# Spread of 1/rms through fp32r high and low diagonals, and squares of the second norms summed into columns

**Profile.** How to read it: one execution, slowest core, us unless ns; L and a number is a source line. 1 busy time by engine, 2 the same in 40 slices (tenths; PEclk the granted TensorE clock), 3 DMA queues, 4 the chain that set the end, 5 groups by cost and what they waited for, 6 DMA issues and landing times.

```text
span 2314.2 us, 30782 instructions
## 1 busy us (share of the span) xinstructions
PE 2173.4 (94%) x11724; PEld 1737.4 (75%) x11724; DVE 1444.1 (62%) x2661; ACT 1019.6 (44%) x1544; POOL 622.0 (27%) x293
## 2 busy tenths in 40 slices
PE   4999999899999999989999989999989998989997
PEld 2777658688888888866667768888867866778886
DVE  3575854389864798766676455415443258379998
ACT  3433752352321333225357254324333257358886
POOL 1231002322232223332410334444443424210001
PEclk8999999799999999988999989999989999999999
DMA  7421112223333233322320113233222323359996
GB/s 265 155 95 61 37 65 91 78 66 117 118 104 125 92 110 123 109 92 77 126 75 1 55 55 100 92 100 97 94 82 83 99 76 74 122 220 410 369 365 263
DMA packets 81758, 285.74 MB, mean 123 GB/s; under 512 B 10665, under 2 KB 13130, under 8 KB 80780
## 3 DMA queue, kind: packets, MB, share of 16 engines
q1 hardware_dynamic: 74768, 259.26, 32.7%
q0 software_dynamic: 3168, 13.68, 1.5%
q10 hardware_dynamic: 3676, 10.84, 1.4%
HBM read 277.96 MB, written 9.48 MB: 124 GB/s over the span
## 4 chain that ended last, share of the span: by engine, by line
PE 75%; DVE 13%; ACT 4%; POOL 2%; issue 2%; DVEq 2%; DMA 2%; SPq 1%; ACTq 0%; POOLq 0%
PE ps L743 32%; PE ps L812 13%; PE ps L1495 5%; DVE ps L2472 4%; PE ps L788 3%; PE ps L1513 3%; PE ps L1105 2%; PE ps L1121 2%; PE ps L1358 2%; PE ps L1054 2%; POOL x L668 1%; PE ps L1162 1%; DVE mlo L2770 1%; PE ps L879 1%; PE ps L871 1%
## 5 line engine op out<-in xcount | busy, mean ns | idle before, releaser
L662 POOL TENSOR_TENSOR wlo<-wraw,whi 128x1024 fp32r<-128x1024 f32 x208 | 505.6, 2433 | 1089.6 <-ACT whi L1536 1089.4
L743 PE MATMUL ps<-hhi,whi 128*128 128x512 f32 x1616 | 586.6, 363 | 6.4 <-POOL wlo L662 5.2
L743 PE MATMUL ps<-hlo,whi 128*128 128x512 f32 x1616 | 580.1, 359 | 0.0
L743 PE MATMUL ps<-hhi,wlo 128*128 128x512 f32 x1616 | 577.2, 357 | 0.0
L1536 ACT ACTIVATE whi<-wraw 128x1024 fp32r<-128x1024 f32 x208 | 219.5, 1056 | 414.0 <-DMA wraw<-in_w_all 162.6
L743 PEld LDWEIGHTS ps<-hhi,whi 128*128 128x128 f32 x1616 | 304.5, 188 | 76.4 <-issue 26.7
L743 PEld LDWEIGHTS ps<-hhi,wlo 128*128 128x128 f32 x1616 | 303.6, 188 | 47.1
L743 PEld LDWEIGHTS ps<-hlo,whi 128*128 128x128 f32 x1616 | 304.5, 188 | 45.1 <-issue 1.0
L2472 DVE CUSTOM_DVE_ANT_0 ps<-wraw,crow,mod 128x256 f32<-128x256 f32 x384 | 240.0, 686 | 13.7 <-issue 4.6
L2770 DVE TENSOR_TENSOR mlo<-mraw,mhi 128x1024 fp32r<-128x1024 f32 x168 | 198.6, 1220 | 6.1 <-ACT mhi L2006 5.1
L812 PE MATMUL ps<-alo,whi 128*128 128x512 f32 (+1 forms) x528 | 188.0, 356 | 0.0
(11 more groups left out here) (375 smaller groups left out, 3491.4 us busy)
## 6 DMA issues: line engine op xcount, KB each, us to landing
wraw<-in_w_all SPq DMA_DIRECT2D x288, 512.0 KB, 3.6
mraw<-in_w_moe SPq DMA_DIRECT2D x168, 512.0 KB, 6.0
mraw_b<-in_w_mod SPq DMA_DIRECT2D x10, 512.0 KB, 15.4
slot_rows<-in_slot_rows ACTq DMA_DIRECT2D x1, 3612.0 KB, 17.8
xs<-slot_rows POOLq DMA_DIRECT2D x7, 516.0 KB, 7.0
mraw_a<-in_w_mod SPq DMA_DIRECT2D x6, 512.0 KB, 10.8
x<-in_xT SPq DMA_DIRECT2D x1, 2048.0 KB, 9.8
fl<-in_four ACTq DMA_DIRECT2D x2, 1024.0 KB, 5.6
```

Source lines behind the costliest of these rows:

```text
L662: pool.tensor_tensor(wlo[:, slot, :], wraw[:, AT_W[n] % RING, :], whi[:, slot, :].bitcast(F32), ALU.subtract).then_inc(lo_split, 1)
L743: m = pe.matmul(ps[:, bank + b, 0:w], a, r[:, c0:c0 + w], start=k == 0 and q == 0, stop=k == KT - 1 and q == 2)
```

**Old kernel.**

| | us |
|---|---|
| time, median of 3 (lowest, highest) | 2317.45 (2311.76, 2321.17) |
| the profiled execution's own time | 2316.0 |
| its span | 2314.2 |
| TensorE busy (PE) | 2173.4 (94%) |
| VectorE busy (DVE) | 1444.1 (62%) |
| ScalarE busy (ACT) | 1019.6 (44%) |
| GpSimd busy (POOL) | 622.0 (27%) |
| mean granted TensorE clock | 0.966 of full |

**Task.**

```python
def rmsnorm(x, g):
    xf = x.astype(jnp.float32)
    y = xf * lax.rsqrt(jnp.mean(xf * xf, axis=-1, keepdims=True) + NORM_EPS)
    return (y * g.astype(jnp.float32)).astype(x.dtype)

def first_block(...):
    for i in range(DEPTH):              # DEPTH = 2
        hx = rmsnorm(x, g_pre_mix[i]) * (1.0 + sc1) + sh1
        ...                             # attention, Fourier, Hyena; w_out
        x = x + ga1 * rmsnorm(mix_x, g_post_mix[i])
        fx = rmsnorm(x, g_pre_ffn[i]) * (1.0 + sc2) + sh2
        yx = conv_ffn(fx, w_up[i], w_ffn_conv[i], b_ffn_conv[i], w_down[i])
        x = x + ga2 * rmsnorm(yx, g_post_ffn[i])
        ...                             # the same for the context, but not in the last layer
```

**Modification.**

`squares` no longer calls `square` and `turn_squares`: for each of the eight tiles it takes every group of 128 tokens of `nsq` as weights and one column of `ones` as moving data, and adds into one PSUM column a group. The copy to `nrow` and the turn go away for three norms; the norm ahead of the second block keeps them. In all nine norms VectorE splits 1/rms into a high part (fp32r) and a low part, and writes the high diagonals and the last two low ones; ScalarE writes the other low ones. `spread` multiplies high and low diagonals by `ones` in fp32r, one pass each, instead of one fp32 product.

```diff
...
@@ -831,13 +835,17 @@
                 pe.matmul(ps[:, bank, 0:P], ident[:, :], ident[:, :], start=True, stop=True)
 
         def squares(key, width):
+
             for k in range(KT):
-                square(key, width, k, 2)
-            turn_squares(key, width)
+                pe.wait_ge(sem("sq_ready"), KT * sq_nth(key) + k + 1)
+                for tt in range(width // P):
+                    m = pe.matmul(ps[:, 2, tt:tt + 1], nsq[:, k % 2, tt * P:tt * P + P], ones[:, 0:1],
+                                  start=k == 0 and tt == 0, stop=k == KT - 1 and tt == width // P - 1)
+                m.then_inc(sem("sq_used"), 1)
 
         def square(key, width, k, bank):
             w, parts = token_parts(width)
-            pe.wait_ge(sem("sq_ready"), (KT + 1) * sq_nth(key) + k + 1)
+            pe.wait_ge(sem("sq_ready"), KT * sq_nth(key) + k + 1)
             for c, t0 in enumerate(parts):
                 m = pe.matmul(ps[32 * c:32 * c + 32, bank, 0:w], ones[:, 0:32], nsq[:, k % 2, t0:t0 + w],
                               start=k == 0, stop=k == KT - 1)
...
@@ -845,7 +853,7 @@
 
         def turn_squares(key, width):
             w, _ = token_parts(width)
-            pe.wait_ge(sem("sq_ready"), (KT + 1) * sq_nth(key) + KT + 1)
+            pe.wait_ge(sem("sq_ready"), KT * sq_nth(key) + KT + 1)
             for tt in range(width // P):
                 c, t0 = tt * P // w, tt * P % w
                 m = pe.matmul(ps[:, 7, SUMS + tt:SUMS + tt + 1], nrow[:, t0:t0 + P], ident[:, 32 * c:32 * c + 1],
...
@@ -861,15 +869,22 @@
 
         def spread(key, width):
 
-            rd = rdiag[:, :, :].rearrange("p t n -> p (t n)")
-            half = width // 2
-            for z in range(2):
-                pe.wait_ge(sem("rdiag_ready"), 2 * nth(key) + z + 1)
-                for c0, w, b in segs[width]:
-                    a, e = max(c0, z * half), min(c0 + w, z * half + half)
-                    if a < e:
-                        m = pe.matmul(ps[:, 6 + b, a - c0:e - c0], ones[:, :], rd[:, a:e], start=True, stop=True)
-            m.then_inc(sem("r_ready"), 1)
+            hi, lo = rdhi[:, :, :].rearrange("p t n -> p (t n)"), rdlo[:, :, :].rearrange("p t n -> p (t n)")
+            cut = width - 2 * P
+            if width == T:
+                pe.wait_ge(sem("rdiag_ready"), 4 * nth(key) + 2)
+                pe.matmul(ps[:, 6, :], ones_r[:, :], hi[:, 0:TX], start=True, stop=False)
+                pe.wait_ge(sem("rdiag_ready"), 4 * nth(key) + 3)
+                pe.matmul(ps[:, 7, 0:TC], ones_r[:, :], hi[:, TX:T], start=True, stop=False)
+                pe.wait_ge(sem("rdiag_ready"), 4 * nth(key) + 4)
+                pe.matmul(ps[:, 7, 0:TC], ones_r[:, :], lo[:, TX:T], start=False, stop=True)
+            else:
+                pe.wait_ge(sem("rdiag_ready"), 4 * nth(key) + 3)
+                pe.matmul(ps[:, 6, :], ones_r[:, :], hi[:, 0:TX], start=True, stop=False)
+                pe.wait_ge(sem("rdiag_ready"), 4 * nth(key) + 4)
+                pe.matmul(ps[:, 6, cut:TX], ones_r[:, :], lo[:, cut:TX], start=False, stop=False)
+            pe.wait_ge(sem("rlow_ready"), nth(key) + 1)
+            pe.matmul(ps[:, 6, 0:cut], ones_r[:, :], lo[:, 0:cut], start=False, stop=True).then_inc(sem("r_ready"), 1)
 
         def mod_sums(src, q, bank, last, done):
 
...
@@ -1535,29 +1549,33 @@
                     act.wait_ge(slab_done, n - 2)
                 act.activation(whi[:, n % RING, :], wraw[:, AT_W[n] % RING, :], ACT.Copy).then_inc(hi_split, 1)
 
-        def rms(key, width):
-            act.activation(rcol[:, 0:width // P], ps[:, 7, SUMS:SUMS + width // P], ACT.Sqrt, bias=eps_c, scale=1.0 / D)\
-               .then_inc(sem("std_ready"), 1)
+        def rms(key, width, sums):
+            act.activation(rcol[:, 0:width // P], sums, ACT.Sqrt, bias=eps_c, scale=1.0 / D).then_inc(sem("std_ready"), 1)
+
+        def low_diagonal(key, width):
+
+            act.wait_ge(sem("rdiag_ready"), 4 * nth(key) + 1)
+            for tt in range(width // P - 2):
+                m = act.activation(rdlo[:, tt, :], ident[:, :], ACT.Copy, scale=rlo[:, tt:tt + 1])
+            m.then_inc(sem("rlow_ready"), 1)
 
         def norm_stats(key, width, post):
             for k, b in enumerate((0, 1, 2, 3, 5, 4, 6, 7)):
                 act.wait_ge(*added(post, b))
                 if k >= 2:
-                    act.wait_ge(sem("sq_used"), (KT + 1) * sq_nth(key) + k - 1)
+                    act.wait_ge(sem("sq_used"), KT * sq_nth(key) + k - 1)
                 act.activation(nsq[:, k % 2, 0:width], x[:, b, 0:width], ACT.Square)\
                    .then_inc(sem("sq_ready"), 1)
-            act.wait_ge(sem("sq_used"), (KT + 1) * sq_nth(key) + KT)
-            w, _ = token_parts(width)
-            act.activation(nrow[:, 0:w], ps[:, 2, 0:w], ACT.Copy).then_inc(sem("sq_ready"), 1)
-            act.wait_ge(sem("sq_used"), (KT + 1) * sq_nth(key) + KT + 1)
-            rms(key, width)
+            act.wait_ge(sem("sq_used"), KT * sq_nth(key) + KT)
+            rms(key, width, ps[:, 2, 0:width // P])
+            low_diagonal(key, width)
 
         def load_sqrt():
             act.activation(consts[:, 15:16], zero_c, ACT.Sqrt)
 
         def summed_rms(key, width):
             act.wait_ge(sem("ysum_used"), sum_nth(key) + 1)
-            rms(key, width)
+            rms(key, width, ps[:, 7, SUMS:SUMS + width // P])
 
         def unnormed(key, width, ready, before, gain, bank):
 
...
@@ -1565,15 +1583,16 @@
                 act.wait_ge(ready, before + k + 1)
                 act.activation(hhi[:, k, 0:width], x[:, k, 0:width], ACT.Copy, scale=gain(k)).then_inc(sem("full_ready"), 1)
                 if k >= 2:
-                    act.wait_ge(sem("sq_used"), (KT + 1) * sq_nth(key) + k - 1)
+                    act.wait_ge(sem("sq_used"), KT * sq_nth(key) + k - 1)
                 act.activation(nsq[:, k % 2, 0:width], x[:, k, 0:width], ACT.Square).then_inc(sem("sq_ready"), 1)
-            act.wait_ge(sem("sq_used"), (KT + 1) * sq_nth(key) + KT)
+            act.wait_ge(sem("sq_used"), KT * sq_nth(key) + KT)
             w, _ = token_parts(width)
             act.activation(nrow[:, 0:w], ps[:, bank, 0:w], ACT.Copy).then_inc(sem("sq_ready"), 1)
             split(B2_SLAB + RING)
-            act.wait_ge(sem("sq_used"), (KT + 1) * sq_nth(key) + KT + 1)
-            rms(key, width)
+            act.wait_ge(sem("sq_used"), KT * sq_nth(key) + KT + 1)
+            rms(key, width, ps[:, 7, SUMS:SUMS + width // P])
             split(B2_SLAB + RING + 1)
+            low_diagonal(key, width)
 
         def norm_apply(key, width, afn, bfn, between=None):
             for k in range(KT):
...
@@ -1859,6 +1879,7 @@
                     rows(OUT_G + q, 6 + q)
             summed_rms((L, "postmix"), W)
             split(S0 + IN_T + OUT_T - 1 + RING)
+            low_diagonal((L, "postmix"), W)
             norm_stats((L, "preffn"), W, (L, "postmix"))
             norm_apply((L, "preffn"), W, *mods(L, 2, 3))
 
...
@@ -1908,6 +1929,7 @@
                 split(F0 + CHUNKS * FFN_SLABS + z)
             summed_rms((L, "postffn"), W)
             split(F0 + CHUNKS * FFN_SLABS + RING - 1)
+            low_diagonal((L, "postffn"), W)
 
 
         unnormed((2, "premix"), TX, sem("x_ready"), 5 * post_nth((1, "postffn")),
...
@@ -2078,11 +2100,20 @@
             n = width // P
             dve.reciprocal(rcol[:, 0:n], rcol[:, 0:n])
             dve.drain()
-            for z in range(2):
-                t0, h = z * n // 2, n // 2
-                dve.tensor_tensor(rdiag[:, t0:t0 + h, :], ident[:, :].unsqueeze(1).to_broadcast([P, h, P]),
-                                  rcol[:, t0:t0 + h].unsqueeze(2).to_broadcast([P, h, P]), ALU.mult)\
+            dve.tensor_copy(rhi[:, 0:n], rcol[:, 0:n])
+            dve.drain()
+            dve.tensor_tensor(rlo[:, 0:n], rcol[:, 0:n], rhi[:, 0:n].bitcast(F32), ALU.subtract)\
+               .then_inc(sem("rdiag_ready"), 1)
+
+            def diagonal(dst, col, t0, h):
+                dve.tensor_tensor(dst[:, t0:t0 + h, :], ident[:, :].unsqueeze(1).to_broadcast([P, h, P]),
+                                  col[:, t0:t0 + h].unsqueeze(2).to_broadcast([P, h, P]), ALU.mult)\
                    .then_inc(sem("rdiag_ready"), 1)
+
+            diagonal(rdhi, rhi[:, :].bitcast(F32), 0, n - 2)
+            diagonal(rdhi, rhi[:, :].bitcast(F32), n - 2, 2)
+            dve.drain()
+            diagonal(rdlo, rlo, n - 2, 2)
             dve.wait_ge(sem("r_ready"), nth(key) + 1)
 
         def add_squares(k, before, width):
```

More of the change, by code:

```diff
@@ L190, in program @@
     ident = sb("ident", [P, P], place(P * 4))
-    ones = sb("ones", [P, P], place(P * 4))
+    ones_r = sb("ones_r", [P, P], place(P * 4), F32R)
+    ones = ones_r[:, :].bitcast(F32)
     headones_o = place(P * 4)
@@ L204, in program @@
     rcol = sb("rcol", [P, T // P], place(T // P * 4))
+    rhi = sb("rhi", [P, T // P], place(T // P * 4), F32R)
```

(10 more changed lines are left out.)

**After the run.** Run time went up by 1.0%.

| | before | after |
|---|---|---|
| time, median (lowest, highest), us | 2318.11 (2311.76, 2321.17), 5 runs | 2340.35 (2338.85, 2344.72), 5 runs |
| ratio to before, 95% interval | | 1.0101 (1.0089 to 1.0114) |
| span of the profiled execution, us | 2314.2 | 2337.1 |
| mean granted TensorE clock | 0.966 | 0.959 |
| TensorE busy (PE), us | 2173.4 | 2192.5 |

The kernel became 1% slower. The busy times of VectorE and ScalarE rose by 14.6 and 7.7 us. The chain of waits of the kernel after shows the norm ahead of layer 1 (columns: start us, us, engine, what; here and in the other chains the short `issue` lines between the rest are left out). Its first lines answer to the squares of the earlier trace rows, and its last four to the spread of the earlier trace rows; the turn of the earlier trace rows is gone.

A forecast was written before the change was run, and what follows sets the result against it. Around the three second norms TensorE alone was taken to set the order. From 2317.45 us, 22 more for the squares and 1.4 back for the wide spreads gave 2338 us, range 2318 to 2346.

The forecast's parts named there:

- The squares become TensorE's own pace, at half clock: Three second norms: twelve one-column instructions per wide tile hide at full clock (1.50 us), set the pace at half (2.72).
- The size of it: Three second norms at half clock: about 9 us more in layer 0, 7.5 ahead of layer 1, 5.2 in layer 1.
- The clock does not hold under one-column sums: Square stages expected at half clock, as such sums let it fall to 0.81 in 31 to 32 us, TensorE busy.
- The strongest way to the other side: Square stages: unbroken TensorE work lifts the clock early, 1.5 us a tile, 2314 us in all; no separate chance given.
- The wide spreads gain 0.7 us each: Two wide norms: spread falls from 2.93 to about 1.3 us in fp32r, less preparation; 0.7 us credited to each.
- The post norms gain nothing: Post norms: no gain, as VectorE's diagonals meet GpSimd's weight split there; two took 4.45 us.

**Why the prediction was right.**

The prediction was 2338 us, the time 2340.35, and the main cause is the one it named: the squares as one-column sums keep TensorE busy at half clock for 20.7, 20.7 and 13.8 us in the three second norms, and make these stages 18.5 us longer. Its steps, one by one:

- **The squares become TensorE's own pace, at half clock: right.** The forecast said that twelve instructions with one moving column per wide tile hide behind the arrival of x at full clock and set the pace at half. In all three stages the granted clock stood at 0.50, with TensorE busy 20.64 of 20.70 us in the wide ones and 13.81 of 13.90 in the narrow one. The new squares alone, with the old spread, took 2338.81 us against 2317.84. With the squares rounded to fp32r, one pass and six instructions a wide tile, the slow clock stayed and the kernel took 2320.70.
- **The size of it: 22 us forecast, 18.5 in the traces** (8.1, 6.4 and 4.0, against 9, 7.5 and 5.2). The row used for the price was the turn, twelve instructions in 2.72 us with their start and end in it. In an unbroken row one costs 0.215 us, so a tile takes 2.58 us, and eight take 20.7 where 21.8 were forecast. Part of the forecast for layer 0 rests on chance: in the profiled execution of the kernel before the turn of the squares ran at full clock there, 1.50 us, and in layer 1 at half, 2.72. With the new spread and the old squares it was the other way round, 2.72 in layer 0 and 1.51 in layer 1.
- **The clock does not hold under one-column sums: right as far as the runs go.** At the start of the kernel after, 2 us into such sums, the clock fell to 0.70 between 30 and 31 us, with TensorE busy throughout. With nine fp32 products of 128x128 put ahead of each square stage and four behind each of its first seven tiles the kernel took 2369.52 us against 2317.84 before; in its first stage the first tile ran at 0.94 of full and took 1.52 us, the next one 2.56 at 0.50, and TensorE was never idle between (though for 1.01 us ahead of the first tile). The strongest way to the other side, that unbroken work lifts the clock early, did not come about in any of the three stages, nor with those products in them. The squares of before, with 256 moving columns, did see the clock rise once: in layer 0 it was 0.88 between 451 and 453 us, with TensorE busy 1.47 of 2.00. The Trainium skill, page "TensorE: Matmul & The Clock Gate", section "What's actually happening", says that the gate goes by how busy TensorE has been recently. In this case's trace the clock does not follow busy time: 20.64 busy of 20.70 us stayed at 0.50 from end to end, and here the measurement decides.
- **The wide spreads gain 0.7 us each: 0.61 measured.** The product fell from 2.94 us to about 1.9 in the chain, not to 1.3, and copy, subtraction and further diagonals took part of it back.
- **The post norms gain nothing: this step missed.** They lost 6.2 us in the chain: 1.55, 2.51, 1.87 and 0.31. The forecast saw that VectorE's diagonals meet GpSimd's weight split, but took the meeting for the same as before. Before, in layer 1, VectorE's two diagonals were done just as the split began; the new copy, subtraction and third diagonal reach into it and wait it out. The timeline of the kernel after, layer 1 `postmix`:

```profile
1354.19 0.17 DVE L2103 CAST rhi<-rcol 128x4 fp32r<-128x4 f32 x1
1354.43 0.16 DVE L2105 TENSOR_TENSOR rlo<-rcol,rhi 128x4 f32<-128x4 f32 x1
1354.52 0.75 DVE L2109 TENSOR_TENSOR rdhi<-ident,rhi 128x256 fp32r<-128x256 f32 x2
1354.93 2.54 POOL L666 TENSOR_TENSOR wlo<-wraw,whi 128x1024 fp32r<-128x1024 f32 x1 [3.96 <-ACT whi L1550]
1355.36 2.40 DVE L2109 TENSOR_TENSOR rdlo<-ident,rlo 128x256 fp32r<-128x256 f32 x1
```

  The last diagonal takes 2.40 us beside the split, for work that takes 0.42 without it. With GpSimd's split moved behind its additions of y to x, and the old squares, the same norm took 3.03 us instead of 5.01. The kernel took 2322.82 us so, and 2322.26 with the spread of before in the same order, as the split then met VectorE's last additions in both. Layer 0's `postffn` is a case of its own: it took 6.56 us with the new squares and the old spread, 6.59 with the old squares and the new spread, and 6.66 with both. In all three the sums ahead of it took 1.51 to 1.58 us and the root came early, so that VectorE's operations fell beside two weight splits in a row; in the kernel before the sums took 2.61 us at half clock, and the diagonals came between the two splits and took 1.03 us. So next to nothing of its 2.5 us is the spread's, and they come with 1.1 us gained in those sums. Without it the post norms lost 3.7.
- **Two more norms were left out of the sum, which took them at nothing.** With the new spread the first norm of layer 0 takes 8.88 us from the root to the first use, with the old 7.39, in every kernel that was traced: ScalarE writes low diagonals before it turns to the copy that the chain waits for. The norm ahead of the second block costs about 2.5 us: its last diagonal takes 2.42 us beside a weight split, and behind the longer wait the next 24 products take 7.30 us instead of 5.75, at 0.51 of full clock at first where it was 1.00 before. With the new spread alone, the old squares kept, the kernel took 2324.02 us against 2317.84.

The Trainium skill, page "SBUF — State Buffer", section "SBUF: two separate sides", says that VectorE and GpSimd share a pair of ports as an exclusive lock, held for a whole instruction, which a VectorE operation with two SBUF inputs also needs against a GpSimd one that reads SBUF. The trace agrees: the last diagonal ended at 1357.76, 0.3 us behind the split's end at 1357.47, at over five times its usual length.

So the total was close in part by luck. The forecast had 3.5 us too much for the squares, and too little for the post norms, 6.2, and for the two norms left out, 4.0. Against that stand 1.1 us in the sums ahead of layer 0's `postffn`, and 3.5 in the long stretch behind the second block's norm, which differs by as much between kernels that are alike there. Whether the new squares would gain anything at full clock was not shown, as no run had them at full clock for more than a tile. At 1.52 us that tile is hardly faster than x arrives: before, the eight tiles of squares in a wide norm began on TensorE within 9.9 us, 1.4 us apart on average.

**What to carry to other kernels.**

A sum over partitions with the data as weights and one moving column costs as many 128-column weight loads as there are token groups, twice over in fp32. Price it at the clock of its stage, 0.215 us an instruction at half clock here and about 0.125 at full (twelve in 1.50 us), and compare it with the pace at which its input arrives. Before VectorE's work is made longer, look at what GpSimd starts behind it: an operation that ended just ahead of a GpSimd operation pays that one's whole length once it slips past its start. Moving the GpSimd operation only moves the meeting, unless it goes where VectorE has nothing of the kind to do. And when a routine is changed that several places call, price each of the places: two of the nine norms here cost 4 us that the sum had left out.

**What the runs showed of the hardware that was not expected.**

- Through a stage of one-column products the clock stayed at half with TensorE busy 20.64 of 20.70 us; with 128-column fp32 products between the tiles it stayed at 0.50 through 25.6 us without a gap.
- VectorE's smallest operations are held up as long as large ones. In the kernel after, ahead of layer 0's `postffn`, a copy and a subtraction of six elements a partition took 1.25 and 2.22 us beside GpSimd's weight splits, and 0.17 us each without. Timeline:

```profile
1036.67 4.64 POOL L666 TENSOR_TENSOR wlo<-wraw,whi 128x1024 fp32r<-128x1024 f32 x2 [7.63 <-ACT whi L1550]
1037.53 0.19 DVE L2101 RECIPROCAL rcol<-rcol 128x6 f32<-128x6 f32 x1 [1.96 <-ACT rcol L1553]
1037.80 1.25 DVE L2103 CAST rhi<-rcol 128x6 fp32r<-128x6 f32 x1
1039.12 2.22 DVE L2105 TENSOR_TENSOR rlo<-rcol,rhi 128x6 f32<-128x6 f32 x1
```

  The reciprocal ran beside the same split in its usual 0.19 us.
